# Five modulation groups of a two-block transformer kernel: row sums on VectorE in place of products on TensorE

## What was changed

The five groups inside the up projections no longer go through the split. Each of their ten chunks (128 x 4 x 512) is taken whole by VectorE, which multiplies row block kk by the conditioning value of its row, `csil[:, kk, j]`, and accumulates in float32 in `SUMS`. Groups 0 and 3 have two columns, so eight operations per chunk, each column with its own accumulator; groups 5, 6 and 9 have one column and spread four operations per chunk over two accumulators. After the second chunk TensorE adds over partitions: eight float32 products with 128x128 weights (the sums) and two moving columns (`sel`). The chunks now lie behind w3 of a step, one per step, in steps 10 and 12 of three up projections and in 6, 8, 12 and 14 of the third. The queue waits for VectorE's last accumulation before it reuses such a raw buffer.

```diff
-MODS = ({12: 0}, {12: 3}, {12: 5, 16: 6}, {12: 9})
+MODS = ({10: (0, 0), 12: (0, 1)}, {10: (3, 0), 12: (3, 1)}, {6: (5, 0), 8: (5, 1), 12: (6, 0), 14: (6, 1)}, {10: (9, 0), 12: (9, 1)})
+BEFORE = {3: 0, 5: 3, 6: 5, 9: 6}
...
             chunk_a(w1, 0, 8, f * 128)
-            if f in mods:
-                plan_mod(mods[f], False, (0,))
             chunk_a(w3, 0, 8, f * 128)
             if f in mods:
-                plan_mod(mods[f], False, (4,))
+                on_dve.add(len(chunks))
+                plan_mod(mods[f][0], (4 * mods[f][1],))
...
 # sync, load(c)
+                elif c - 3 in on_dve:
+                    q.wait_ge(DMD, ("whole", c - 3))
                 elif c >= 3:
                     q.wait_ge(MOD, ("whole", c - 3))
...
 # tensor
             def modulation(g, i):
-                for h in (2 * i, 2 * i + 1):
-                    n = w.take()
-                    for k in range(2):
-                        kk = 2 * h + k
-                        if kk == 0:
-                            empty(7)
-                            q.wait_ge(DMD, "c4")
-                        q.wait_ge(WHI, n)
-                        e.matmul(bank[7][0:4, :], c4[:, kk, :], hi_part(n)[:, k, :], start=kk == 0, stop=False)
-                        low_done(q, n)
-                        m = e.matmul(bank[7][0:4, :], c4[:, kk, :], lo_part(n)[:, k, :], start=False, stop=kk == 7)
-                    w.give_back()
-                    m.then_inc(MM.did(("w", n), ("mod", g)), 1)
+                b = 7
+                q.wait_ge(DMD, ("sums", g))
+                q.wait_ge(PST, "sel")
+                empty(b)
+                for j in range(4):
+                    for m in range(2):
+                        at = 2 * m if g < 4 else 0
+                        mm = e.matmul(bank[b][:, 2 * j:2 * j + 2], SUMS[i][m][:, j * 128:(j + 1) * 128], sel[:, at:at + 2],
+                                      start=m == 0, stop=m == 1)
+                mm.then_inc(MOD.did(("columns", g)), 1)
+                emptied[b] = ((DMD, g),)
...
             def ffn_mods(i):
                 at = {}
-                for f, g in MODS[i].items():
-                    at[f + 0.5] = lambda g=g: modulation(g, 0)
-                    at[f] = lambda g=g: modulation(g, 1)
-                    at[f + 2] = lambda g=g: mod_columns(g, 7, 4)
-                if i == 2:
-                    at[14], at[16] = (lambda: mod_columns(5, 7, 4)), (lambda: modulation(6, 1))
+                for f, (g, h) in MODS[i].items():
+                    at[f] = w.take_whole
+                    if h:
+                        at[f + 2] = lambda g=g: modulation(g, i)
                 return at
...
 # vector
+            def modulation(i, g, h):
+                c = w.take_whole()
+                chunk_here(q, c)
+                q.wait_ge(AMD, ("silu", 1))
+                if h == 0 and g:
+                    q.wait_ge(MOD, ("columns", BEFORE[g]))
+                for k in range(4):
+                    for m in range(2) if g < 4 else (k % 2,):
+                        kk, j, acc = 4 * h + k, m if g < 4 else 0, SUMS[i][m]
+                        if kk < (1 if g < 4 else 2):
+                            e.tensor_scalar(acc[:, :], raw_whole(c)[:, k, :], csil[:, kk, j:j + 1], None, ALU.mult).then_inc(
+                                DMD.did(("sum", g, m, kk), ("whole", c), ("sums", g)), 1)
+                        else:
+                            q.wait_ge(DMD, ("sum", g, m, kk - (1 if g < 4 else 2)))
+                            e.scalar_tensor_tensor(acc[:, :], raw_whole(c)[:, k, :], csil[:, kk, j:j + 1], acc[:, :], ALU.mult, ALU.add).then_inc(
+                                DMD.did(("sum", g, m, kk), ("whole", c), ("sums", g)), 1)
...
             def ffn_mods(i):
                 at = {}
-                for f, g in MODS[i].items():
-                    at[f + 0.5] = lambda: w.pass_by(2)
-                    at[f] = lambda: w.pass_by(2)
-                    at[f + 2] = lambda g=g: mod_columns(g, 7)
+                for f, (g, h) in MODS[i].items():
+                    at[f] = lambda g=g, h=h: modulation(i, g, h)
+                for f, (g, h) in MODS[i].items():
+                    if h:
+                        at[f + 2] = lambda g=g: mod_columns(g, 7)
```

More of the change, by code:

```diff
@@ L186, in plan @@
 def plan(I):
-    chunks = []
+    chunks, on_dve = [], set()
     def chunk_a(w, k0, nk, c0, width=256, bw=128):
@@ L198, in chunk_b, with plan_mod @@
         chunks.append((src, nk, width, [(slice(a, a + n), slice(0, width), n, width) for a in range(0, nk, n)]))
-    def plan_mod(n, as_it_comes, ks=(0, 4)):
+    def plan_mod(n, ks=(0, 4)):
         for k in ks:
             chunk_b(I["w_mod_2"][0], k, 4, n * 512, 512)
-            if as_it_comes:
-                chunks[-1] = (*chunks[-1][:3], [])
+            chunks[-1] = (*chunks[-1][:3], [])
     def plan_ffn(w1, w3, w2, last=False, mods={}):
@@ L223, in plan @@
         plan_ffn(I["ffn_w1"][l, 0], I["ffn_w3"][l, 0], I["ffn_w2"][l, 0], mods=MODS[2 * l])
-        plan_mod((1, 7)[l], True)
+        plan_mod((1, 7)[l])
         w = I["w_in"][l]
@@ L240, in plan @@
             chunk_b(I["w_out"][l], k, 2, 0, 1024)
-        plan_mod((2, 8)[l], True)
+        plan_mod((2, 8)[l])
         plan_ffn(I["ffn_w1"][l, 1], I["ffn_w3"][l, 1], I["ffn_w2"][l, 1], mods=MODS[2 * l + 1])
-        plan_mod((4, 10)[l], True)
+        plan_mod((4, 10)[l])
     w = I["w_in_2"][0]
@@ L265, in plan @@
         chunk_a(I["w_out_2"][0], 0, 8, c)
-    plan_mod(11, True)
+    plan_mod(11)
     plan_ffn(I["w_ffn_gate_2"][0], I["w_ffn_up_2"][0], I["w_ffn_down_2"][0], last=True)
@@ L269, in plan @@
     parts = [(c, j) for c in range(len(chunks)) for j in range(len(chunks[c][3]))]
-    return chunks, parts, whole, before_bias
+    return chunks, parts, whole, on_dve, before_bias
 MOVES, STANDS = 48, 0
@@ L371, in program @@
     with ctx:
-        chunks, parts, whole, before_bias = plan(I)
+        chunks, parts, whole, on_dve, before_bias = plan(I)
         of_chunk = {}
@@ L401, in program @@
         XTf = sb(ctx, "XTf", [128, 8, T])
-        c4 = sb(ctx, "c4", [128, 8, 4], F32R)
         half = sb(ctx, "half", [128, 16])
+        csil = sb(ctx, "csil", [128, 8, 2])
+        sel = sb(ctx, "sel", [128, 4])
+        g2c = sb(ctx, "g2c", [128, 8])
         HCh = sb(ctx, "HCh", [128, 8, 512], F32R)
@@ L408, in program @@
         sh = sb(ctx, "sh", [128, 48, 2])
-        csil = sb(ctx, "csil", [128, 8, 2])
         g1c = sb(ctx, "g1c", [128, 8, 2])
-        g2c = sb(ctx, "g2c", [128, 8])
         sv2 = sb(ctx, "sv2", [128, 112])
         cmb = sb(ctx, "cmb", [4, 2])
-        sb(ctx, "gap0", [128, 16])
+        sb(ctx, "gap0", [128, 40])
         ident = cst[:, C_ID:C_ID + 128]
@@ L438, in program @@
             ffn1 = ffn_bufs(st, "ffn1")
+            sums1 = some(st, "sums1", 2, [128, 512])
         with ExitStack() as st:
@@ L463, in program @@
             ffn3 = ffn_bufs(st, "ffn3")
+            sums3 = some(st, "sums3", 2, [128, 512])
         xst.close()
@@ L509, in program @@
         FFN = [ffn1, ffn1, ffn1, ffn3, ffn4]
+        SUMS = [sums1, sums1, sums1, sums3]
         def cc(a, n):
@@ L1382, in turn_x, with mod_row @@
                                  ACTF.Copy).then_inc(XHI.did(("x", s, t, c)), 1)
[L1384 to L1390, removed]
+            def mod_row(g):
+                q.wait_ge(MOD, ("mod", g))
+                q.wait_ge(MOD, ("columns", g - 1))
+                e.activation(spare[0:2, :], bank[3][0:2, :], ACTF.Copy).then_inc(AMD.did(("row", g)), 1)
             def ffn_up(i, at):
@@ L1409, in ffn_up @@
                         at[f]()
[L1411 to L1414, removed]
             def turn_rows():
@@ L1426, in ffn_mods @@
                 at = {}
-                for f, g in MODS[i].items():
-                    at[f + 0.5] = lambda g=g: modulation(g, 0)
-                    at[f] = lambda g=g: modulation(g, 1)
+                for f in MODS[i]:
+                    at[f] = w.take_whole
                 if i == 0:
@@ L1440, in layernorm @@
                 w.take_whole()
-                mod_row(g, 3, 2)
+                mod_row(g)
                 if turn:
@@ L1793, in second @@
                         XHI.did(("h2", k)), 1)
-                mod_row(11, 3, 2)
+                mod_row(11)
                 ffn_up(4, {})
@@ L1824, in scalar @@
                     w.take_whole()
-                    mod_row(10, 3, 2)
+                    mod_row(10)
             second()
@@ L2419, in ffn_up @@
             def ffn_up(i):
-                mods = MODS[i] if i < 4 else {}
                 for f in range(0, NF, 2):
[L2422 to L2427, removed]
+                    w.pass_by(4)
+                    if i < 4 and f in MODS[i]:
+                        w.take_whole()
             def layernorm(j):
@@ L2583, in gpsimd @@
             load_rows()
+            e.memset(sel[:, :], 0.0).then_inc(PST.did("sel0"), 1)
```

(3 more changed lines are left out.)

## The computation

```python
def _swiglu(x, w1, w3, w2):                   # x is 256 x 1024, w1 and w3 1024 x 2816
    return (jax.nn.silu(x @ w1) * (x @ w3)) @ w2

# second block
mod = jax.nn.silu(c) @ w_mod[layer] + b_mod[layer]          # c: 1 x 1024, w_mod: 1024 x 6144
mod_c = jax.nn.silu(c_ctx) @ w_mod[layer] + b_mod[layer]
sh1, sc1, g1, sh2, sc2, g2 = jnp.split(mod[:, None, :], N_MOD, axis=-1)
...
h = modulate(rmsnorm(x, norm1_g[layer]), sh1, sc1)
hc = modulate(rmsnorm(ctx, norm1_g[layer]), sh1c, sc1c)
```

## Baseline

| | before |
|---|---|
| time, median of three | 1850.56 us |
| profiled execution: time / span | 1842.32 / 1840.6 us |
| TensorE busy (matmuls / weight loads) | 1807.9 us, 98% / 1615.1 us, 88% |
| VectorE busy | 1123.9 us, 61% |
| ScalarE busy | 891.9 us, 48% |
| granted TensorE clock, mean | 0.993 |
| DMA, mean over the span | 180 GB/s |
| high part of a weight part (L1373, ScalarE) | 1.05 us each, 569 of them |
| low part of a weight part (L1837, VectorE) | 1.24 us each, 557 of them |
| longest wait of TensorE in an up projection or elsewhere, in the view of waits | 6.2 us, once, for L1373 |

### One profiled run, no edit

How to read it: one execution, slowest core, us unless ns; L and a number is a source line. 1 busy time by engine, 2 the same in 40 slices (tenths; PEclk the granted TensorE clock), 3 DMA queues, 4 the chain that set the end, 5 groups by cost and what they waited for, 6 DMA issues and landing times.

```text
span 1840.6 us, 31147 instructions
## 1 busy us (share of the span) xinstructions
PE 1807.9 (98%) x12859; PEld 1615.1 (88%) x12859; DVE 1123.9 (61%) x1703; ACT 891.9 (48%) x1437; POOL 247.1 (13%) x261
## 2 busy tenths in 40 slices
PE   9999999999999999999999999999998999999999
PEld 8998699999899879986899997999776777879999
DVE  5664586676666465655675776566653645566553
ACT  5553344664455435643535753555344345445543
POOL 2000232111200020002321212000110722100000
PEclk9999999999999999999999999999998999999999
DMA  8665654446666566664745455765444223346663
GB/s 287 205 208 183 232 184 162 159 139 206 206 196 217 187 204 201 231 206 161 260 156 182 138 184 200 225 216 184 161 135 129 92 70 114 115 135 210 196 195 114
DMA packets 252397, 330.58 MB, mean 180 GB/s; under 512 B 13162, under 2 KB 213072, under 8 KB 252256
## 3 DMA queue, kind: packets, MB, share of 16 engines
q1 hardware_dynamic: 248240, 315.31, 52.3%
q0 software_dynamic: 4016, 13.27, 2.1%
HBM read 327.51 MB, written 1.05 MB: 179 GB/s over the span
## 4 chain that ended last, share of the span: by engine, by line
PE 63%; issue 23%; DVE 6%; DMA 3%; POOL 2%; ACT 2%; SPq 1%; DVEq 0%; POOLq 0%; ACTq 0%
PE bank L684 15%; PE bank L687 14%; PE bank L685 14%; PE bank L707 4%; PE bank L709 4%; PE bank L710 4%; DMA G<-in_lam_dram 1%; DVE X L1909 1%; DVE wlo L1837 1%; PE bank L1243 1%; SPq L653 1%; DMA raw<-in_w_in_dram 1%; POOL rs L2432 1%; ACT whi L1373 1%; PE bank L1221 1%
## 5 line engine op out<-in xcount | busy, mean ns | idle before, releaser
L1837 DVE TENSOR_TENSOR wlo<-raw,whi 128x1024 fp32r<-128x1024 f32 (+1 forms) x557 | 686.3, 1238 | 404.7 <-ACT whi L1373 398.2
L1373 ACT ACTIVATE whi<-raw 128x1024 fp32r<-128x1024 f32 (+1 forms) x569 | 595.3, 1053 | 404.3 <-PE bank L710 171.4
L684 PE MATMUL bank<-XTh,whi 128*128 128x256 f32 x2048 | 576.8, 282 | 2.0 <-DVE XTl L1846 2.0
L685 PE MATMUL bank<-XTl,whi 128*128 128x256 f32 x2048 | 567.2, 277 | 0.0
L687 PE MATMUL bank<-XTh,wlo 128*128 128x256 f32 x2048 | 567.1, 277 | 0.0
L684 PEld LDWEIGHTS bank<-XTh,whi 128*128 128x128 f32 x2048 | 385.2, 188 | 7.1 <-DVE XTl L1846 2.7
L685 PEld LDWEIGHTS bank<-XTl,whi 128*128 128x128 f32 x2048 | 385.0, 188 | 1.4
L687 PEld LDWEIGHTS bank<-XTh,wlo 128*128 128x128 f32 x2048 | 384.7, 188 | 0.0
L684 PE MATMUL bank<-HCh,whi 128*128 128x256 f32 (+1 forms) x936 | 270.0, 288 | 8.9 <-ACT whi L1373 6.2
L685 PE MATMUL bank<-HCl,whi 128*128 128x256 f32 (+1 forms) x936 | 264.7, 283 | 0.0
L687 PE MATMUL bank<-HCh,wlo 128*128 128x256 f32 (+1 forms) x936 | 264.5, 283 | 0.0
(11 more groups left out here) (329 smaller groups left out, 2317.2 us busy)
## 6 DMA issues: line engine op xcount, KB each, us to landing
raw<-in_ffn_w_dram SPq DMA_DIRECT2D x131, 1024.0 KB, 5.1
raw<-in_w_in_dram SPq DMA_DIRECT2D x76, 1024.0 KB, 5.0
raw<-in_w_mod_dram SPq DMA_DIRECT2D x24, 1024.0 KB, 5.0
raw<-in_w_branch_dram SPq DMA_DIRECT2D x16, 1024.0 KB, 4.9
raw<-in_w_out_dram SPq DMA_DIRECT2D x12, 1024.0 KB, 4.9
raw<-in_w_ffn_gate_dram SPq DMA_DIRECT2D x11, 1024.0 KB, 5.1
raw<-in_w_ffn_up_dram SPq DMA_DIRECT2D x11, 1024.0 KB, 5.1
raw<-in_w_ffn_down_dram SPq DMA_DIRECT2D x8, 1024.0 KB, 5.1
```

What stands on the lines that cost most here:

```text
L684: e.matmul(o, hi[:, k, w0:w0 + nc_], xh, start=first and k == 0, stop=False)
L685: e.matmul(o, hi[:, k, w0:w0 + nc_], xl, start=False, stop=False)
L1373: e.activation(hi_part(n), raw_part(n), ACTF.Copy).then_inc(WHI.did(n), 1)
L1837: e.tensor_tensor(lo_part(n), raw_part(n), hi_part(n).bitcast(F32), ALU.subtract).then_inc(WLO.did(n), 1)
```

## Forecast, written ahead of the run

TensorE was taken to bound the kernel where the change acts. Waits of 28 to 48 us less about 13 us saved gave 15 to 35 us slower, taken as 23: 1874 us, range 1856 to 1889.

## On the chip

Slower: a run takes 2.1% more time than it did.

The changed kernel takes 1883.93 us (median of four: 1880.08, 1881.49, 1886.37 and 1889.92 us) against 1848.62 us before (the three runs listed above and a fourth of 1846.67 us). The ratio is 1.021, with a 95% interval of 1.0181 to 1.0238: 2.1% slower, 35.3 us. The profiled execution has a span of 1878.3 us against 1840.6 us.

The account below looks back on a forecast made before the run.

Parts of the forecast that it names:

- the late release of the raw buffers: Up projections: VectorE reaches a modulation chunk some 2.1 us after TensorE's step, holding its buffer until 7.5 or 4.8 us.
- Where VectorE ends and the load begins: Modulation chunks: eight accumulations of 0.68 us hold the buffer until 7.5 us, four until 4.8 us; only then loads follow.
- Ready weights: Weights behind a chunk: ready 15 to 17 us after the step's end (two columns), 12.5 to 15 us (one).
- The waits: TensorE in up projections: 4 to 6 us at four two-column chunks, 2 to 4 us at six one-column; 28 to 48 us.
- TensorE's saving: Up projections: 18.6 us of products removed, 5 us given back by new column products; TensorE gains about 13 us.
- The rival, VectorE's longer work: Up projections: the longer VectorE stretch can also delay one low part; no size or separate chance given.
- The side on which it could have ended otherwise: Weight stream: late release hides behind weights already loaded, only TensorE's saving is left, about 1838 us; chance of faster 0.11.

## Looking back

### Why the prediction was right

The prediction was that the kernel becomes slower, 1874 us within 1856 to 1889 us, since the raw buffers of the modulation chunks come back too late for the weights behind them. Measured were 1883.93 us against 1848.62 us, 35.3 us slower.

**The main cause is the late release of the raw buffers, and it is shown.** VectorE comes to a modulation chunk only after the second tile of its step. In the changed kernel's first two-column chunk the sums ended at 84.60 us, the weights behind it in the queue were issued at 85.09 us, landed at 92.45 us, and TensorE, which had gone through its four parts at 89.2 us, waited 4.48 us for their high part. Over the four up projections TensorE waited 27.3 us for weights, and 25.5 of them stand at weights that were loaded late (20.1 us for high parts, 5.4 us for the low parts of the same weights). With the buffer given back at once, and as much work left to VectorE in the same place but on another tile, the waits for high parts fell to 3.5 us and the kernel took 1865.1 us, 18.4 us over the kernel before in its session: the release alone is worth 17 of the 35 us. With the same sums one step earlier in VectorE's order, which moves the release and the sums together, the kernel took 1855.0 us, 8.4 us over the kernel before in its session (ratio 1.0041 against 1.021): 27 of the 35 us came back, and none of the 20.1 us stayed.

**Where VectorE ends and the load begins: right to a microsecond.** Forecast was the end of the sums 7.5 us after TensorE ended the step, from eight operations of 0.68 us. The six accumulations are 0.746 us long each but overlap, and took 4.06 us together; with the two first operations (0.481 us each) it was 4.9 us in all, and the end came some 7 us after the step's end. Ready weights were forecast at 15 to 17 us after it and were there at about 16 to 17 us (high part 93.5 us, low part 94.8 us).

**The waits: right in kind, too large.** The forecast had 4 to 6 us at each of four two-column chunks and 2 to 4 us at each of six one-column chunks, 28 to 48 us. Measured were 15.1 us in the first two up projections, 3.8 us a chunk, and 12.3 us in the other two, 2.0 us a chunk: 27.3 us in all. The term was too large by some 11 us at its middle. The forecast put another load ahead of the late weights at all ten chunks. That is so only at the first chunk of a group, where the wait was 5.2, 5.3, 2.8, 5.4 and 2.4 us. Behind the second chunk the weights are next in the queue and come in 5.1 us instead of some 8, which makes some 3 us of the difference, and the wait was 1.7, 2.8, 0.0, 1.0 and 0.7 us.

**TensorE's saving: right.** Forecast 13 us; the removed products and the column products (1.84 us a group, forecast 2.1, against 1.05 before) give 14.6 us.

**Two costs were left out, and that the time still fell near the forecast is in part luck.** Behind a wait of 4.48 us the mean granted clock from 94 to 101 us was 0.51, the level of 1.2 GHz, with products 0.21 us apart instead of 0.113. There are seven such stretches of 11 to 28 products, behind waits of 0.3 to 5.0 us, and together they cost 14.3 us in the four up projections. The Trainium skill, page "TensorE: Matmul & The Clock Gate", Part 1, says that the gate on TensorE's clock has just these two levels and that an idle TensorE falls to the lower one; the trace agrees, with 0.51 after a gap of 4.48 us and 1.00 again from 101 us. The second cost is the pace of the products at the full clock, 0.1178 instead of 0.1133 us, another 8.8 us. The kernel before with nothing but its tiles moved to the new addresses was slower by 0.4% (0.18 to 0.62%), so addresses alone can bring a cost of about this size. But the changed kernel with its tiles put back to the old addresses was slower still, 1903.0 us, so what brings the slower pace stays open. Waits 27.3, low clock 14.3, pace 8.8, less 9.4 for all else: 41.0 us in the up projections, and 3.3 us less elsewhere, give the 37.7 us between the two profiled spans. Against the forecast, the waits were 11 us too large, and the two costs that were left out came to 23 us.

**The rival, VectorE's longer work, is a second and smaller cause.** The prediction had it in half a sentence, a late low part. In the changed kernel only 1.8 us of waits stand right behind VectorE's sums. It was more where late loads no longer hid it: 8.7 us with the buffer given back at once, 8.5 us with the sums one step earlier. Of these 7.0 and 8.5 us stand at second chunks with eight accumulations, 5.4 us of VectorE in one piece. With the sums one step earlier and only four operations per chunk (one conditioning vector left out of groups 0 and 3) no wait for weights was left in the up projections, and the kernel took 1835.0 us, 7.4 us less than the one before in the same session.

**The side on which it could have ended otherwise** was that buffers run far enough ahead and 1838 us come out. They did not. The kernel with the sums one step earlier and four operations per chunk came near to it, so the saving on TensorE is there once nobody waits for weights, though that kernel leaves out sums that are needed.

### What to carry to other kernels

When work moves from TensorE to another engine, ask first when that engine reaches it in its own order, and what it holds until then: here a buffer of the weight stream, given back one step too late, cost more than the products that were saved, while the very same work one step earlier cost only a quarter (8.4 us instead of 35.3). Ask also what stands in the queue between the late buffer and the weights that are needed. Beside a wait of TensorE, price the slow clock behind it: here 27.3 us of waits came with 14.3 us of slow products, and a slow stretch cost 1 to 3 us whether the wait before it had been 0.3 or 5.0 us. And break a long piece of work on the engine that also feeds the critical one into pieces shorter than its lead.

### What the runs showed of the hardware that was not expected

- Two paces at one clock. Products of 128x128 weights with 256 columns in fp32r started 0.1133 or 0.1178 us apart for tens to hundreds of microseconds, at a granted clock of 1.00, and changed from one to the other, among other places, at a product of another kind (55 us) or a wait. Over the program the slower pace was worth 8.9 us in the kernel before, 16.2 in the changed kernel, 18.9 in the kernel before with its tiles moved by 16 bytes, 25.5 in the changed kernel with the sums one step earlier, and 40.9 in the changed kernel with its tiles put back by 16 bytes. The last had nearly the same waits as the changed kernel (26.9 against 28.0 us) and took 1903.0 us. So moves of tiles by 16 bytes with the same work cost 0.4% one way and 1.0% the other, and these runs don't let one foresee it. What decides the pace stays open, and no kernel here changed it alone.
- The slow clock does not go by the length of the wait alone. A wait of 4.96 us was followed by 11 products at the low clock, one of 4.48 us by 28, one of 1.68 us by 18. Behind the products that add over partitions (two columns each, 1.8 us together) a wait of 0.78 us was followed by 28 and one of 0.30 us by 17, while behind the same products and 0.51 us of waiting the clock stayed full.
- Loads that are issued together land one behind the other: the modulation chunk 5.1 us after its issue, the weights issued 0.46 us later after 7.4 us, the third after 9.3 us, at 386 GB/s. The Trainium skill, page "DMA: Bandwidth & Descriptors", section "Queues, rings and completion order", says that each DMA engine takes the descriptors of a ring in order; the landing times agree.
- An accumulation on VectorE with both inputs in SBUF took 746 ns for 128x512, where the kernel before has 676 ns for one with an input in PSUM; multiplying by a column alone took 481 ns. Eight such accumulations in a row took 5.38 us, since they overlap.
